# A two-layer trunk step on one core: who hands a tile's last weight slot back to GpSimd

## The edit

GpSimd gets a helper, release, that waits for the set_full signal of the tile which used a slot last and then raises w_used for it; it is called just before the split that reuses the slot. ScalarE and VectorE no longer raise w_used. Since the tile that belongs to a slot differs from phase to phase, GpSimd's loops over p1, out and the start of up and down are written out, the loop over the merge starts one round of slots later, and the first four merge splits come before it. TensorE's and SyncE's programs are unchanged.

```diff
--- before.py
+++ after.py
@@ -121,9 +121,9 @@
 BRANCH_SPLIT = tuple(sum(n for _, n in BRANCH_CHUNKS[:b + 1]) for b in range(4))
 SPLIT_ORDER = (0, 1, 2, 3, 6, 7, 8, 9, 4, 5)
 
+P1_USE = (0, 0, 0, 0, 1, 1, 1, 1, 2, 2, 3, 3, 4, 4, 5, 5)
 MERGE_PLAN = ((0, 0, None), (2, 0, 0), (1, 0, None), (3, 0, 1), (0, 1, None), (2, 1, 2), (1, 1, None), (3, 1, 3))
-GATE_LAST_SLOT = tuple((3 * b + 1) % SLOTS for b in range(4))
-BRANCH_LAST_SLOT = tuple((3 * b + 2) % SLOTS for b in range(4))
+MERGE_LAST = {3 * (i // 2) + 1 + i % 2: (s, half) for i, (s, half, _) in enumerate(MERGE_PLAN)}
 
 SQ_PRE, SQ_P1, SQ_OUT, SQ_DOWN, SQ_LAYER = 0, 8, 13, 21, 21
 NSUM, NDIAG, NINV = 6, 6, 4
@@ -481,19 +481,21 @@
                 pool.wait_ge(w_split[s], ring_round(L, phase, nth + 1) + r)
                 pool.sem_inc(raw_empty[s], 1)
 
-            def split_linear(L, phase, rounds, first=0):
-                with pool.Fori(0, rounds - first) as r:
-                    for s in range(SLOTS):
-                        split(L, phase, r, first, s, TILES)
+            def release(L, phase, s, k, slot):
+
+                pool.wait_ge(set_full[s], set_use(L, phase, s, k + 1))
+                pool.sem_inc(w_used[slot], 1)
 
             for s in range(SLOTS):
                 pool.sem_inc(w_used[s], 1)
 
             with pool.Fori(0, DEPTH) as L:
 
-                for s in range(SLOTS):
-                    split(L, "p1", 0, 0, s, TILES, 1)
-                split_linear(L, "p1", P1_BLOCKS // SLOTS, 1)
+                for n in range(P1_BLOCKS):
+                    if n >= 2 * SLOTS and n % 2 and n != 9:
+                        t = (n - 5) // 2
+                        release(L, "p1", P1_SET[t], P1_USE[t], n % SLOTS)
+                    split(L, "p1", 0, n // SLOTS, n % SLOTS, TILES, 1 if n < SLOTS else None)
 
                 pool.wait_ge(conv_in, 2 * L + 1)
                 pool.sem_inc(pool_steps, 1)
@@ -506,12 +508,62 @@
                         pool.tensor_tensor(conv_acc[:, 0, 0:CLEN], conv_acc[:, 0, 0:CLEN], dst, ALU.add)
                         pool.drain()
                 pool.sem_inc(conv_done, 1)
+                for s in range(SLOTS):
+                    if s % 2:
+                        t = P1_TILES - 2 + s // 2
+                        release(L, "p1", P1_SET[t], P1_USE[t], s)
+                    split(L, "merge", 0, 0, s, TILES)
+
+
                 with pool.Fori(0, DC) as d:
-                    for b, n in enumerate(MERGE_SIZES):
-                        split(L, "merge", d * MERGE_ROUNDS, b // SLOTS, b % SLOTS, n)
-                split_linear(L, "out", OUT_BLOCKS // SLOTS)
-                split_linear(L, "up", UP_BLOCKS // SLOTS)
-                split_linear(L, "down", DOWN_BLOCKS // SLOTS)
+                    for b in range(SLOTS, len(MERGE_SIZES) + SLOTS):
+                        if b - SLOTS in MERGE_LAST:
+                            s, half = MERGE_LAST[b - SLOTS]
+                            release(L, "merge", s, d * 2 + half, b % SLOTS)
+                        split(L, "merge", d * MERGE_ROUNDS, b // SLOTS, b % SLOTS, (MERGE_SIZES + MERGE_SIZES)[b])
+
+                for n in range(SLOTS, OUT_BLOCKS):
+                    if n == 11:
+                        release(L, "out", 3, 0, n % SLOTS)
+                    elif n > 11 and n % 2:
+                        release(L, "out", (n - 13) // 2, 1, n % SLOTS)
+                    split(L, "out", 0, n // SLOTS, n % SLOTS, TILES)
+
+                def up_half(first, i, r, nth):
+
+                    for s in range(SLOTS):
+                        if s % 2:
+                            release(L, "up", (0 if first else 2) + s // 2, i, s)
+                        split(L, "up", r, nth, s, TILES)
+
+                for s in range(SLOTS):
+                    if s % 2:
+                        release(L, "out", 2 + s // 2, 1, s)
+                    split(L, "up", 0, 0, s, TILES)
+                for s in range(SLOTS):
+                    split(L, "up", 0, 1, s, TILES)
+                for s in range(SLOTS):
+                    if s == 3:
+                        release(L, "up", 3, 0, s)
+                    split(L, "up", 0, 2, s, TILES)
+                up_half(True, 1, 0, 3)
+                with pool.Fori(0, FFC // 2 - 2) as i:
+                    up_half(False, i + 1, i * 2, 4)
+                    up_half(True, i + 2, i * 2, 5)
+
+                def down_round(r, nth, after=None):
+                    for s in range(SLOTS):
+                        if after is not None and s in after:
+                            release(L, *after[s], s)
+                        split(L, "down", r, nth, s, TILES)
+
+                down_round(0, 0, {1: ("up", 2, FFC // 2 - 1), 3: ("up", 3, FFC // 2 - 1)})
+                with pool.Fori(0, 5) as r:
+                    down_round(r, 1)
+                down_round(0, 6, {1: ("down", 3, 0)})
+                with pool.Fori(0, DOWN_BLOCKS // SLOTS - 7) as r:
+                    down_round(r, 7)
+                release(L, "down", 3, 1, 3)
 
 
         @block.tensor
@@ -1015,8 +1067,6 @@
 
                     s = P1_SET[t]
                     full(L, "p1", s, uses[s])
-                    if t >= 3:
-                        ac.sem_inc(w_used[(2 * t + 1) % SLOTS], 1)
                     uses[s] += 1
                     return s
 
@@ -1175,7 +1225,6 @@
                 def merge_step(d):
                     for b, (s, k) in enumerate((s, k) for s, k, branch in MERGE_PLAN if branch is None):
                         ac.wait_ge(set_full[s], set_use(L, "merge", s, k + 1) + d * 2)
-                        ac.sem_inc(w_used[GATE_LAST_SLOT[b]], 1)
                         if b == 3:
                             load_ada(L, 1, d)
                             keep_ada(s, mod[:, bass.ds(d * ADA_TRIO + ADA, ADA_TRIO), :]).then_inc(mod_ready, 1)
@@ -1204,8 +1253,6 @@
                 for i in range(2):
                     for j in range(4):
                         full(L, "out", j, i)
-                        if i or j == 3:
-                            ac.sem_inc(w_used[(2 * j + 1) % SLOTS], 1)
                         if i == 1 and j == 0:
                             load_ada(L, ADA_TRIOS + 1)
                             keep_ada(j, mod[:, FFC:ADA, :], 0, 2)
@@ -1226,8 +1273,6 @@
                             hi_part(0, 0)
                             hi_part(1, 1)
                         ac.wait_ge(set_full[j], set_use(L, "up", j, 1) + i)
-                        if not first or j == 3:
-                            ac.sem_inc(w_used[(2 * j + 1) % SLOTS], 1)
                         if j == ada_set and keep is not None:
                             if keep == "rows":
                                 load_ada(L, ADA_TRIOS + trio[0] + 1, trio[1])
@@ -1275,8 +1320,6 @@
                 def outputs(q):
                     for s in range(4):
                         full(L, "down", s, q)
-                        if s == 3:
-                            ac.sem_inc(w_used[((q + 1) * FFC - 1) % SLOTS], 1)
                         output_tile(s, 4 * q + s, L, SQ_DOWN + 4 * q + s, q == 0 and s == 0)
                         if q == 1:
                             square_of_scaled(DC // 2 + s, down_sq2, L * 2 * DC + DC + DC // 2 + s)
@@ -1745,7 +1788,6 @@
                         if b == 1:
                             ada(ada_trio(L, 1) + d)
                         dv.wait_ge(set_full[s], set_use(L, "merge", s, k + 1) + d * 2)
-                        dv.sem_inc(w_used[BRANCH_LAST_SLOT[b]], 1)
                         dv.wait_ge(gate_ready, (L * DC + d) * 4 + (b + 1))
                         dst = macc if b == 0 else mtmp
                         dv.scalar_tensor_tensor(out=two(dst[:, :]), in0=two(gate_t[:, b % 2, :]), scalar=1.0, in1=halves(s),
```

## The program it belongs to

```python
def trunk_layer(x, mod, lp, row, col, ctx):
    sh1, sc1, g1, sh2, sc2, g2 = jnp.split(mod[:, None, :], 6, axis=-1)
    h = rmsnorm(x, lp['pre_mix_g']) * (1.0 + sc1) + sh1
    mix, c_kv, k_pe = token_mixing(h, lp, row, col, ctx)
    x = x + g1 * rmsnorm(mix, lp['post_mix_g'])
    h = rmsnorm(x, lp['pre_ffn_g']) * (1.0 + sc2) + sh2
    x = x + g2 * rmsnorm(conv_ffn(h, lp), lp['post_ffn_g'])
    return x, c_kv, k_pe

def token_mixing(h, lp, row, col, ctx):
    proj = h @ lp['w_in']                  # q, kv, convolution, gMLP, pooling inputs and gates
    ...                                    # attention, convolution, gMLP and pooling branches
    gates = jax.nn.sigmoid(gate_logits + lp['b_gate']).reshape(B, L, N_BRANCH, D_MODEL)
    merged = (gates[:, :, 0] * branch_a + gates[:, :, 1] * branch_b
              + gates[:, :, 2] * branch_c + gates[:, :, 3] * branch_d)
    return merged @ lp['w_out'], c_kv, k_pe

def conv_ffn(h, lp):
    up = depthwise_conv(h @ lp['ffn_up'], lp['ffn_dw'], lp['ffn_dw_b'])
    gate, val = up[..., :D_FF], up[..., D_FF:]
    return (jax.nn.silu(gate) * val) @ lp['ffn_down']
```

## The kernel as it stood

| | before |
|---|---|
| median of 3 timed runs | 2626.98 us (2626.27 to 2635.49) |
| profiled execution, first to last instruction (its span) | 2629.4 us |
| TensorE matmul busy (PE) | 2378.7 us, 90% |
| VectorE busy (DVE) | 1830.6 us, 70% |
| ScalarE busy (ACT) | 563.6 us, 21% |
| GpSimd busy (POOL) | 1328.9 us, 51% |
| mean granted TensorE clock | 0.953 of full speed |

### Its profile

The page is one execution under the profiler, slowest core; times in us unless marked ns, Lnnn a source line. Parts: engine busy times, 40 slices in busy tenths (PEclk is TensorE's granted clock), DMA queues, the critical chain, the costliest instruction groups (busy, mean ns, idle before and its releaser), DMA issues.

```text
span 2629.4 us, 44700 instructions
## 1 busy us (share of the span) xinstructions
PE 2378.7 (90%) x14854; PEld 2202.1 (84%) x14854; DVE 1830.6 (70%) x2422; ACT 563.6 (21%) x1165; POOL 1328.9 (51%) x1254
## 2 busy tenths in 40 slices
PE   5897889999988999999969889899999799999996
PEld 5894448999987899999969745699999699999986
DVE  7658765543588888976683786555536898988566
ACT  1203432011132111123221144410112211111232
POOL 1459313556552656565535771165565346656552
PEclk9998999999998999999979989999999799999998
DMA  5210002334331323322202101143333223323221
GB/s 217 57 57 13 29 21 90 97 117 122 103 113 29 118 91 104 112 69 68 71 28 89 35 11 40 32 125 97 116 122 96 67 81 97 119 84 100 72 65 52
DMA packets 100493, 212.02 MB, mean 81 GB/s; under 512 B 10208, under 2 KB 17824, under 8 KB 100384
## 3 DMA queue, kind: packets, MB, share of 16 engines
q1 hardware_dynamic: 83680, 149.01, 19.1%
q10 hardware_dynamic: 16704, 61.64, 6.6%
HBM read 207.69 MB, written 2.92 MB: 80 GB/s over the span
## 4 chain that ended last, share of the span: by engine, by line
PE 53%; DVE 19%; DVEq 17%; issue 5%; ACT 4%; DMA 2%; POOL 1%; ACTq 1%; POOLq 0%; SPq 0%
PE ps L538 32%; PE ps L882 8%; DVEq L1808 4%; DVEq L1392 4%; DVE ada_part L1389 3%; PE ps L754 3%; DVEq L1814 3%; PE ps L558 2%; PE ps L700 2%; DVE x L1413 1%; DVEq L1663 1%; DVE up_y L1806 1%; DVE yb L1411 1%; PE ps L571 1%; PE ps L730 1%
## 5 line engine op out<-in xcount | busy, mean ns | idle before, releaser
L475 POOL TENSOR_SCALAR w_hi<-w_raw 128x512 fp32r<-128x512 f32 x552 | 379.6, 688 | 1154.3 <-PE ps L538 228.2
L479 POOL TENSOR_TENSOR w_lo<-w_raw,w_hi 128x512 fp32r<-128x512 f32 (+2 forms) x576 | 777.7, 1352 | 83.1 <-issue 5.0
L538 PE MATMUL ps<-h_hi,w_hi 128*128 128x320 f32 x2688 | 623.3, 313 | 31.2 <-POOL w_lo L479 31.2
L538 PE MATMUL ps<-h_lo,w_hi 128*128 128x320 f32 x2688 | 617.6, 311 | 0.0
L538 PE MATMUL ps<-h_hi,w_lo 128*128 128x320 f32 x2688 | 616.9, 311 | 0.0
L538 PEld LDWEIGHTS ps<-h_hi,w_hi 128*128 128x128 f32 x2688 | 452.1, 190 | 37.1 <-POOL w_lo L479 35.6
L538 PEld LDWEIGHTS ps<-h_hi,w_lo 128*128 128x128 f32 x2688 | 453.8, 190 | 0.0
L538 PEld LDWEIGHTS ps<-h_lo,w_hi 128*128 128x128 f32 x2688 | 453.5, 190 | 0.0
L1389 DVE SCALAR_TENSOR_TENSOR ada_part<-ada_raw,cond,ada_part 128x384 f32<-128x384 f32 x448 | 341.3, 803 | 17.1
L1811 DVE SCALAR_TENSOR_TENSOR up_y<-up_x,par,up_y 128x644 f32<-128x644 f32 x176 | 213.0, 1250 | 13.9 <-issue 12.7
L1831 DVE TENSOR_TENSOR a_lo<-act,a_hi 128x640 fp32r<-128x640 f32 x80 | 127.6, 1599 | 103.0 <-ACT a_hi L1265 99.6
(11 more groups left out here) (260 smaller groups left out, 3739.3 us busy)
## 6 DMA issues: line engine op xcount, KB each, us to landing
w_raw<-in_w_lin_dram SPq DMA_DIRECT2D x360, 256.0 KB, 2.6
ada_raw<-in_w_ada_dram ACTq DMA_DIRECT2D x32, 1536.0 KB, 6.7
w_raw<-in_w_merge_dram SPq DMA_DIRECT2D x144, 256.0 KB, 2.7
ada_pre<-in_w_ada_dram ACTq DMA_DIRECT2D x4, 2048.0 KB, 18.3
w_raw<-in_w_merge_dram SPq DMA_DIRECT2D x48, 128.0 KB, 2.0
pw<-in_w_pair_dram SPq DMA_DIRECT2D x8, 640.0 KB, 3.9
x<-in_x_dram ACTq DMA_DIRECT2D x8, 320.0 KB, 14.9
out_y_dram<-x SPq DMA_DIRECT2D x8, 320.0 KB, 2.2
```

The source lines that it names most:

```text
L475: pool.tensor_scalar(w_hi[:, s, 0:n * P], raw, 1.0, 0.0, ALU.mult, ALU.add)
L479: last = pool.tensor_tensor(w_lo[:, s, part], w_raw[:, s, part], w_hi[:, s, part], ALU.subtract)
L538: last = pe.matmul(ps[:, 2 * s + j, 0:HALF], w, a[:, j * HALF:(j + 1) * HALF], start=(k == 0 and i == 0), stop=(k == total - 1 and i == 2))
```

## Timing with the edit

Change in run time: +0.16%.

| | before | after |
|---|---|---|
| median of 18 timed runs each | 2628.60 us (2624.04 to 2635.49) | 2632.97 us (2627.01 to 2639.68) |
| ratio after / before | | 1.0016, 95% interval 1.0009 to 1.0024 |
| profiled execution, its span | 2629.4 us | 2635.5 us |
| PE / DVE / POOL busy | 2378.7 / 1830.6 / 1328.9 us | 2386.6 / 1879.9 / 1343.8 us |
| mean granted TensorE clock | 0.953 | 0.947 |

The change made the kernel slower by 0.16%, where 15 us (0.6%) less had been forecast. In the changed file TensorE's product of an output tile is L590 (before L538), its small product with the adaptive sum is L623 (before L571), VectorE's adaptive sum is L1432 (before L1389), and the down projection is L934 (before L882).

The account below looks back on a forecast made before the run. In the up projection TensorE waits for GpSimd's splits, but VectorE, nearly as full, limits the gain. From 2627 us it took 13 us there and 2 us elsewhere: 2612 us, range 2601 to 2623.

Parts of the forecast that it names:

- In the merge TensorE never waits for GpSimd, and earlier splits there buy nothing.: Merge: TensorE has no waits for GpSimd there, so handing slots back earlier was given no gain.
- its way to the slow side: Up projection: GpSimd's splits spread over VectorE's work; 1 us lost in each of 22 up steps would end at about 2634 us.
- the adaptive sums might suffer less: Fast side: earlier splits falling onto VectorE's adaptive sums, perhaps hurt less than the convolution, could bring the time to 2600 us.
- So the up projection gives 13.0 us.: Up projection: of VectorE's idle time only its up_x waits go, 7.3 us in layer 1 and 5.7 us in layer 2.
- The stalls of 14.1 us a layer: Up projection: TensorE's waits for GpSimd's late splits, 14.1 us in each layer, expected to go but not to be the gain.
- VectorE's waits for up_x: Up projection: VectorE's idle time that follows from a late TensorE, 7.3 us in layer 1 and 5.7 us in layer 2.
- The other two waits ... I count 2 us of them.: Outside the up projection: the other two of 16 waits hold 3.0 us, of which 2 us were counted as gain.

## Looking back

### Why the prediction was wrong

The forecast was a gain of 13 us in the up projection, 2 us elsewhere and nothing in the merge, 2612 us in all; the kernel took 2632.97 us, 0.16% more than before. The main cause of the measured outcome: in the merge, VectorE's late hand-over of the branch slots had kept GpSimd idle beside VectorE's adaptive sum (the conditioning weights for a small TensorE product), and the change took that pause away. In the first merge step of each layer the sum's 14 instructions then took 12.89 us instead of 10.53 us, TensorE waited 3.6 us for it instead of 1.0 us, and afterwards ran at half clock (0.50 granted) for about 8 us. This step grew by 5.1 us in layer 1 and 5.7 us in layer 2, 10.8 us in all. With the change made in the merge alone the kernel took 2638.25 us against 2630.07 us of the kernel before, timed again beside it (ratio 1.0028); with VectorE's hand-over alone put back into the changed kernel it took 2621.50 us (0.9970), and TensorE's wait was gone.

**"In the merge TensorE never waits for GpSimd, and earlier splits there buy nothing."** The wait was read rightly, and this is still the step that failed: that nothing is bought was taken for nothing being paid. GpSimd's idle time was priced at zero, because no engine waits for GpSimd there. But its splits slow the sum's instructions, which read two fp32 inputs from SBUF. The 14 instructions took 8.80 us where GpSimd was busy for 2.87 us of them (splits cut to 128 columns, every signal as early as in the changed kernel), 9.29 us at 2.58 us (VectorE's hand-over put back), 10.53 us at 3.89 us (before) and 12.89 us at 8.75 us (the change). The first two stand the other way round, so busy time alone does not set the length. The Trainium skill's page "SBUF — State Buffer", section "Who interferes with whom", says that a VectorE instruction with two SBUF inputs contends with a GpSimd instruction that reads SBUF. These runs agree, and it was mainly VectorE that paid: over the whole span the mean of the sums' instructions rose from 803 to 927 ns, that of GpSimd's w_hi splits only from 688 to 711 ns.

**The prediction did name this, as its way to the slow side, and sought it in the wrong place.** It expected up to 1 us lost on VectorE in each of the 22 up steps, and thought the adaptive sums might suffer less. It was the sums that suffered (56.0 us more in all, while an instruction of the up projection's convolution fell from 1245 to 1186 ns in layer 1, and VectorE's busy time there stayed at about 280 us), and the place that paid most was a single step per layer. In the later merge steps the longer sum is hidden: the six later runs of 252 products between two sums still take 37.04 us each. In the first one the sum begins only when its weights land, at 428.7 us in layer 1, and TensorE is ready for it at 439.3 us.

**What a stall costs afterwards had no term in the sum.** Of the 5.1 us in layer 1, the longer wait is 2.6 us. The rest is mostly the lower clock: the 12 small products after the wait took 2.72 us instead of 1.63 us, and the 252 that follow 39.78 us instead of 38.47 us before (where a shorter dip followed its 0.96 us wait, in layer 1 only) and of 37.04 us with no wait.

**"So the up projection gives 13.0 us."** The stalls of 14.1 us a layer went, as forecast. But from the output projection's column sums (789.94 us before) to the last long run of products of the down projection (1264.99 us before), the changed kernel gained only 1.9 us in layer 1 (475.05 to 473.13 us) and 2.3 us in layer 2 (475.42 to 473.17 us). The failed step is that VectorE's waits for up_x, 7.3 and 5.7 us, would all vanish: 3.3 us stayed in each layer. TensorE, no longer held by GpSimd, ran ahead to its next product with an adaptive sum and waited there, 8.8 us in each up projection, 6.6 us of it at one place, ending at 897.2 us in layer 1; the clock then stood at 0.50 to 904 us, and VectorE's next wait for up_x was 3.0 us. Into the down projection it waited 4.4 us instead of 2.1 us for VectorE, again with the clock at 0.50 for 3 us behind it. The waits come with the new hand-back outside the merge: with the merge as before and all else changed, TensorE waited 8.6 us for the sums in layer 1's up projection, and with the merge alone changed 0.7 us. How much of the missing gain each of them took is argued from the trace; no run isolates it.

**"The other two waits ... I count 2 us of them."** This went better than forecast. The input projection gave about 2.9 us in layer 1 (its first copy of q came at 204.63 instead of 207.50 us) and about 0.9 us in layer 2, counted there from the last long run of the down projection.

Added up from the traces: 10.8 us lost in the first merge steps, 3.8 us gained in the input projections, 4.2 us gained in up and down, and the attention stages 2.9 us longer make 5.7 us lost, against 6.1 us between the two spans. The attention part cannot be put down to the change: two kernels with the same program up to there, the changed one and the one with the merge as before, took 206.62 and 202.62 us for it in layer 1. What makes it vary stays open.

### What to carry to other kernels

Before taking away a wait of an engine that nobody waits for, ask what runs beside it while it stands still: here a signal passed on late was the brake that kept GpSimd off VectorE's one critical sum, and putting that single brake back turned 0.16% slower into 0.30% faster. When stalls of the leading engine are removed, follow it to the next thing it has to wait for, since it will reach that sooner, and count a wait of some microseconds on TensorE with the half-clock stretch behind it.

### What the runs showed of the hardware that was not expected

A wait of 3.6 us on TensorE cost about as much again afterwards: 0.50 of the clock from 442.8 to 450 us and 0.82 to 454 us, although it was busy almost throughout. The 12 small products took 2.72 us and the next 252 took 39.78 us, where they took 1.50 and 37.04 us in the changed kernel with VectorE's hand-over put back, in which TensorE did not wait. Shorter waits did not behave alike. In the kernel before, 0.96 us in layer 1 left the clock at 0.65 in the 4.7 us after it, while 1.0 us in layer 2 left it at 1.00, by these stretches:

```profile
441.30:446.00 4.70, 4.52 (x23) 4.53 (x24) 3.95 (x5) 0.00 (x0) 3.92 (x4) 0.65 0.19 56
...
1718.00:1721.00 3.00, 2.22 (x18) 2.22 (x19) 2.52 (x4) 0.00 (x0) 2.54 (x3) 1.00 0.00 0
```
